# New order of work at the stage changes and in front of the recurrent block of a two-trunk transformer kernel

## The edit

The modulation sums become sixteen products with one column of output each, in one bank; one copy takes them, and it stands behind the root. The sums that were due at the second SwiGLU layer and at the shared K/V move to the shared K/V and to the third layer. A one-column root at the end of each SwiGLU, attention and expert stage is added. The first products of a stage use the high part of the operand alone, and those with the low part follow. The third SwiGLU layer's transposes, as those of all SwiGLU layers, use banks 0 to 3. In the recurrent block the order becomes: decay and rate products, k, r, the gate's hidden products, decay sums, v, the gate's second products.

```diff
 PROJ = [("qkv_a", 6, "act"), ("wo_a", 2, "dve"), ("kv_b", 4, "act"), ("q_b", 2, "act"), ("wo_b", 2, "dve"),
-        ("rwkv_r", 2, "act"), ("rwkv_k", 2, "act"), ("rwkv_v", 2, "act"),
         ("lora_w", 2, "dve"), ("lora_a", 2, "dve"),
+        ("rwkv_k", 2, "act"), ("rwkv_r", 2, "act"), ("rwkv_v", 2, "act"),
...
-MODS = ["mix_a", "q_a", "ffn1", "kv", "mix_b", "ffn3", "mix_r"]
+MODS = ["mix_a", "q_a", "kv", "ffn2", "mix_b", "ffn3", "mix_r"]
...
-        rE = [B[7], B[8], B[9]]
+        rE = [B[7], B[8], xt[:].rearrange("p (a b) c -> p a (b c)", a=TB)]
...
+        rW = wkx[:, 0:2 * D].rearrange("p (a b) -> p a b", a=TB)
...
+        def tr_bank(name, b):
+            return bank[b if name[:3] == "ffn" else 4 + b]
...
+        def rk_sum(h, j):
+            return bank[(5, 6, 7, 4)[2 * h + j]][:, :]
...
-                for b in range(4):
-                    mm(bank[4 + b][0:1, :], cst("upto", TB, SEQ)[:, 0, SEQ - 1:SEQ], mod_acc[r % 2][:, b * BANK:(b + 1) * BANK],
-                       signal=mod_pe)
+                for c in range(MODW // P):
+                    mm(bank[7][:, c:c + 1], mod_acc[r % 2].rearrange("p (m c) -> p c m", m=P)[:, c, :], cst("upto", TB, SEQ)[:, 0, SEQ - 1:SEQ],
+                       signal=mod_pe if c == MODW // P - 1 else None)
...
+                if name == "ffn2":
+                    wait_taken(pe, PROJ_AT["kv_b"] + 3)
                 pe.wait_ge(tr_src, n + 1)
                 for b in range(4):
-                    if name in MODS:
-                        pe.wait_ge(mod_take, 4 * MODS.index(name) + b + 1)
-                    elif n:
+                    if n and name not in MODS:
                         pe.wait_ge(tr_act if b < 2 else tr_dve, 2 * (n - 1) + b % 2 + 1)
+                    if name in MODS and b == 3:
+                        pe.wait_ge(mod_take, MODS.index(name) + 1)
                     for k in (2 * b, 2 * b + 1):
                         for h in range(TB):
                             c = (k % 2) * SEQ + h * P
-                            mm(bank[4 + b][:, c:c + P], src[:, h, k * P:(k + 1) * P], ident, transpose=True,
+                            mm(tr_bank(name, b)[:, c:c + P], src[:, h, k * P:(k + 1) * P], ident, transpose=True,
                                signal=tr_pe if k % 2 and h else None)
...
-                        if b == first:
-                            pe.wait_ge(xs_lo, 2 * SPLIT_NO[name] + u + 1)
                         pe.wait_ge(sp_lo, SPLIT_AT[name] + 2 * (b - first) + u + 1)
                         hi, w = [v.rearrange("p (k n) -> p k n", k=4) for v in (hi_units(u), ring_r[:, s, :])]
+                        if b == first and u == 0:
+                            for h in range(TB):
+                                t = slice(h * P, (h + 1) * P)
+                                for k in range(4):
+                                    o = bank[2 * (b % 2) + h][:, :]
+                                    mm(o, xt_r[:, k, t], hi[:, k, :], k == 0, False)
+                                    mm(o, xt_r[:, k, t], w[:, k, :], False, False)
+                            pe.wait_ge(xs_lo, 2 * SPLIT_NO[name] + 1)
+                            for h in range(TB):
+                                t = slice(h * P, (h + 1) * P)
+                                for k in range(4):
+                                    mm(bank[2 * (b % 2) + h][:, :], x_lo(k)[:, t], hi[:, k, :], False, False,
+                                       signal=w_free if h and k == 3 else None)
+                            pe.wait_ge(xs_lo, 2 * SPLIT_NO[name] + 2)
+                            continue
...
+            def first_gate(n, out, hi, w):
+                t = slice(0, P)
+                for k in range(KC):
+                    mm(out, hi[:, k, t], xt_r[:, k, :], k == 0, False)
+                    mm(out, w[:, k, t], xt_r[:, k, :], False, False)
+                for k in range(KC):
+                    if k % 4 == 0:
+                        pe.wait_ge(xs_lo, 2 * SPLIT_NO[f"ffn{n}"] + k // 4 + 1)
+                    mm(out, hi[:, k, t], x_lo(k), False, k == KC - 1)
...
+                        if s == 0 and c == 0 and w is wg:
+                            first_gate(n, bank[4 + q % 4][:, 0:SEQ], hi, w)
+                            continue
                         for k in range(KC):
-                            if s == 0 and c == 0 and w is wg and k == 4:
-                                pe.wait_ge(xs_lo, 2 * SPLIT_NO[f"ffn{n}"] + 2)
...
-                pe.wait_ge(xs_lo, 2 * SPLIT_NO[f"ffn{n}"] + 1 + n % 2)
...
+            def decay_and_rate():
+                s1, s2 = fetch(3), None
                 w1 = ring[:, s1, 0:512].rearrange("p (k n) -> p k n", k=KC)
                 a1 = ring[:, s1, 512:1024].rearrange("p (k n) -> p k n", k=KC)
+                hidden(0, bank[4][0:64, 0:SEQ], lambda k: w1[:, k, :])
+                hidden(1, bank[5][0:64, 0:SEQ], lambda k: a1[:, k, :])
+                pe.wait_ge(lo_act, 1)
+                expand("lora_w", lo[0:64, 0:SEQ], ring[0:64, s1, 1024:2048])
+                owed[0] += 1
+                s2 = fetch(1)
+                pe.wait_ge(lo_act, 2)
+                expand("lora_a", lo[0:64, SEQ:2 * SEQ], ring[0:64, s2, 0:1024])
+                owed[0] += 1
+            def gate_hidden():
+                s = fetch(1)
+                g1 = ring[:, s, 0:1280].rearrange("p (k n) -> p k n", k=KC)
+                hidden(4, bank[6][:, 0:SEQ], lambda k: g1[:, k, 0:P])
+                hidden(4, bank[7][0:32, 0:SEQ], lambda k: g1[:, k, P:P + 32])
+                owed[0] += 1
+            def decay_sums():
+                pe.wait_ge(rk_f, 1)
+                for h in range(TB):
                     for k in range(KC):
+                        mm(bank[4][:, 4 * k + 2 * h:4 * k + 2 * h + 2], rS[:, h, k * P:(k + 1) * P], cst("decay_of"),
+                           signal=rk_c if h and k == KC - 1 else None)
+                pe.wait_ge(lo_act, 4)
+                for h in range(TB):
                     for j in range(2):
+                        if h and j:
+                            pe.wait_ge(rk_f, 4)
+                        mm(rk_sum(h, j), cst("decay_upto"), rS[:, h, j * BANK:(j + 1) * BANK],
+                           signal=rk_c if h and j else None)
+            def gate_out():
+                s = fetch(2)
+                pe.wait_ge(rk_f, 12)
+                pe.wait_ge(rk_z, 5)
+                for n, (j, h) in enumerate(((0, 0), (0, 1), (1, 0), (1, 1))):
+                    o, t = bank[4 + n][:, :], slice(h * P, h * P + P)
+                    mm(o, lo[:, 2 * SEQ:3 * SEQ][:, t], ring[:, s, j * BANK:(j + 1) * BANK], True, False)
+                    mm(o, lo[0:32, 3 * SEQ:4 * SEQ][:, t], ring[0:32, s, D + j * BANK:D + (j + 1) * BANK], False, True,
+                       signal=lg_pe)
                 owed[0] += 1
...
+            decay_and_rate()
+            pe.wait_ge(xi_set, 3)
+            project("rwkv_k", tokens_of(xi[0]))
+            pe.wait_ge(xi_set, 4)
+            project("rwkv_r", tokens_of(xi[1]))
+            gate_hidden()
+            decay_sums()
+            pe.wait_ge(xi_set, 6)
+            project("rwkv_v", tokens_of(xi[1]))
+            gate_out()
...
             def mod_row(r):
-                for b in range(4):
-                    act.wait_ge(mod_pe, 4 * r + b + 1)
-                    if b == 0:
-                        act.wait_ge(mod_pe, 4 * r + 4)
-                    act.activation(mod_acc[r % 2][0:1, b * BANK:(b + 1) * BANK], bank[4 + b][0:1, :], ACT.Copy)\
-                       .then_inc(mod_take, 1)
-                act.wait_ge(mod_take, 4 * r + 4)
-                act.dma_start(mods[r:r + 1, :], mod_acc[r % 2][0:1, :]).then_inc(mod_out[r % 2], 16)
+                act.wait_ge(mod_pe, r + 1)
+                act.activation(mod_acc[r % 2][:, 0:MODW // P], bank[7][:, 0:MODW // P], ACT.Copy).then_inc(mod_take, 1)
+                act.wait_ge(mod_take, r + 1)
+                act.dma_start(mods[r].rearrange("(p c) -> p c", p=P), mod_acc[r % 2][:, 0:MODW // P])\
+                    .then_inc(mod_out[r % 2], 16)
+            def ready_sqrt():
+                act.activation(tiny(250, 1), ident[:, 0:1], ACT.Sqrt)
...
+            root(1)
             mod_row(0)
-            root(1)
...
-            mod_row(2)
             root(2)
             transposes("ffn1", xt_r, "ffn2_0")
             ffn(1)
             split(hi_proj(0), 2)
-            mod_row(3)
             root(3)
+            mod_row(2)
             transposes("kv", xt_r, "kv")
             take_split("kv_b", columns(K, V))
             transposes("k_b", KT)
             root(4)
             act.wait_ge(tr_pe, 4 * TRANS_AT["k_b"] + 4)
             ffn_first()
+            mod_row(3)
...
             act.wait_ge(rk_z, 1)
             act.activation(rS[:], rS[:], ACT.Sigmoid).then_inc(rk_f, 1)
             act.wait_ge(rk_z, 2)
             act.activation(rA[:], rA[:], ACT.Sigmoid).then_inc(rk_f, 1)
```

(113 more changed lines are left out.)

29 lines of the change are left out of this document (5 added, 24 removed).

## What the kernel has to compute

```python
def rmsnorm(x, g):
    xf = x.astype(jnp.float32)
    y = xf * lax.rsqrt(jnp.mean(xf * xf, axis=-1, keepdims=True) + RMS_EPS)
    return (y * g.astype(jnp.float32)).astype(x.dtype)
...
    mod = cs @ ada_w[l] + ada_b[l]
...
def rwkv7_time_mix(...):
    xx = jnp.pad(h, ((0, 0), (1, 0), (0, 0)))[:, :-1] - h
    xr, xw, xk, xv, xa, xg = [h + xx * mu[i] for i in range(6)]
    r, k, v = jnp.einsum('nbsd,nde->nbse', jnp.stack([xr, xk, xv]), w_rkv)
    w_log = -jnp.exp((-jax.nn.softplus(-(w0 + jnp.tanh(xw @ w1) @ w2)) - 0.5))
    a = jax.nn.sigmoid(a0 + (xa @ a1) @ a2)
    g = jax.nn.sigmoid(xg @ g1) @ g2
    kk = heads(k * k_k)
    kk = kk / jnp.maximum(jnp.sqrt(jnp.sum(kk * kk, -1, keepdims=True)), 1e-12)
    k = k * (1 + (a - 1) * k_a)
    y = wkv7_scan(rh, jnp.exp(heads(w_log)), kh, vh, -kk, kk * ah)
    bonus = (jnp.sum(rh * kh * r_k, -1, keepdims=True) * vh)
```

## Where the time went without the edit

| | before |
|---|---|
| measured, median of 3 runs | 2842.57 us (2830.61 to 2849.82) |
| the profiled execution: time, span | 2836.06 us, 2834.2 us |
| TensorE products busy | 2421.3 us (85%) |
| VectorE / ScalarE / GpSimd busy | 1432.9 / 704.3 / 879.8 us |
| mean granted clock of TensorE | 0.934 |
| 32 products of two columns each (`decay_of`), 1338.57 to 1343.2 | 4.64 us |
| 192 records of 128x512 products of r, k and v | 84.3 us |
| 8 records of the decay's or the rate's second product | 3.70 us |
| 32 records of the gate's first products | 7.29 us |

### One profiled run, no edit

The page is one execution under the profiler, slowest core; times in us unless marked ns, Lnnn a source line. Parts: engine busy times, 40 slices in busy tenths (PEclk is TensorE's granted clock), DMA queues, the critical chain, the costliest instruction groups (busy, mean ns, idle before and its releaser), DMA issues.

```text
span 2834.2 us, 40407 instructions
## 1 busy us (share of the span) xinstructions
PE 2421.3 (85%) x15976; PEld 1682.0 (59%) x15976; DVE 1432.9 (51%) x1927; ACT 704.3 (25%) x991; POOL 879.8 (31%) x520
## 2 busy tenths in 40 slices
PE   7998869987998889979885789989867868889885
PEld 6986649976997679934683433333356653334332
DVE  7876667876965478633764322212166561222213
ACT  3333423324333433312210111111123421111110
POOL 5888788888830068200242100000001000000000
PEclk9998879988999899989897999999988879999998
DMA  7765436765764156533102799999933129999995
GB/s 292 244 245 179 164 119 223 251 222 180 253 209 139 60 208 240 190 120 121 47 11 79 305 421 421 421 422 422 421 145 134 55 87 419 418 419 421 421 422 238
DMA packets 109860, 694.84 MB, mean 245 GB/s; under 512 B 14423, under 2 KB 15767, under 8 KB 34855
## 3 DMA queue, kind: packets, MB, share of 16 engines
q1 hardware_dynamic: 88704, 618.10, 55.9%
q0 software_dynamic: 21024, 74.99, 7.6%
q10 hardware_dynamic: 14, 0.06, 0.0%
HBM read 691.99 MB, written 1.11 MB: 245 GB/s over the span
## 4 chain that ended last, share of the span: by engine, by line
PE 48%; DMA 26%; DVE 9%; POOL 8%; issue 6%; ACT 2%; SPq 1%; POOLq 0%; DVEq 0%; ACTq 0%
PE bank L672 46%; DMA ring<-in_moe_wup 11%; DMA ring<-in_moe_wgate 11%; POOL wkx L2592 2%; DMA wkx<-in_ada_w 2%; PE bank L670 2%; POOL wkx L2596 2%; POOL wkx L2598 1%; DVE ring_r L1857 1%; POOL B L2592 1%; SPq L582 1%; POOL mix_t L2601 1%; POOL B L2604 0%; DMA B<-in_ada_w 0%; DMA const<-in_const 0%
## 5 line engine op out<-in xcount | busy, mean ns | idle before, releaser
L672 PE MATMUL bank<-ring,B 128*64 128x512 f32 (+1 forms) x3264 | 779.2, 597 | 114.7 <-DMA ring<-in_moe_wgate 69.0
L1857 DVE TENSOR_TENSOR ring_r<-ring,B_r 128x2048 fp32r<-128x2048 f32 x184 | 526.7, 2882 | 221.1 <-ACT B_r L1416 220.8
L672 PEld LDWEIGHTS bank<-ring,B 128*64 128x64 f32 (+1 forms) x3264 | 268.9, 140 | 582.5 <-issue 569.4
L672 PE MATMUL bank<-B_r 128*128 128x512 f32 (+1 forms) x1928 | 513.6, 353 | 17.6 <-DVE B L2100 9.7
L1416 ACT ACTIVATE B_r<-ring 128x2048 fp32r<-128x2048 f32 x184 | 347.0, 1908 | 318.2 <-PE bank L672 315.9
L672 PE MATMUL bank<-xt_r,B_r 128*128 128x256 f32 x1408 | 401.2, 285 | 24.5 <-issue 8.9
L672 PEld LDWEIGHTS bank<-B_r 128*128 128x128 f32 x1928 | 334.6, 194 | 111.1 <-issue 57.2
L672 PE MATMUL bank<-xt_r,ring_r 128*128 128x256 f32 x1408 | 399.2, 283 | 0.0
L672 PEld LDWEIGHTS bank<-xt_r,B_r 128*128 128x128 f32 x1408 | 269.1, 191 | 27.9 <-issue 24.5
L672 PEld LDWEIGHTS bank<-xt_r,ring_r 128*128 128x128 f32 x1408 | 270.5, 192 | 0.0
L670 PE MATMUL bank<-const,B 128*128 128x128 f32 x688 | 124.8, 345 | 144.6 <-issue 25.0
(11 more groups left out here) (334 smaller groups left out, 3052.2 us busy)
## 6 DMA issues: line engine op xcount, KB each, us to landing
ring<-in_moe_wgate SPq DMA_DIRECT2D x128, 1024.0 KB, 8.5
ring<-in_moe_wup SPq DMA_DIRECT2D x128, 1024.0 KB, 8.7
ring<-in_moe_wdown SPq DMA_DIRECT2D x128, 1024.0 KB, 9.9
ring<-in_ffn_w_gate SPq DMA_DIRECT2D x44, 1024.0 KB, 4.9
ring<-in_ffn_w_up SPq DMA_DIRECT2D x44, 1024.0 KB, 4.9
ring<-in_ffn_w_down SPq DMA_DIRECT2D x44, 1024.0 KB, 4.9
wkx<-in_ada_w POOLq DMA_DIRECT2D x72, 512.0 KB, 6.2
B<-in_ada_w POOLq DMA_DIRECT2D x24, 512.0 KB, 8.2
```

The lines of the kernel that those rows point to most:

```text
L672: ins = pe.matmul(out, lhsT, rhs, start=start, stop=stop, skip_group_check=True)
L1857: dve.tensor_tensor(ring_r[:, slot, :], ring[:, slot, :], f32(hi), ALU.subtract).then_inc(sp_lo, 1)
```

## A guess before measuring

A chain through all engines, not one engine, was taken to bound the changed stretches. Terms 16 + 4 - 4 - 4 + 3 + 18 + 13 = 46 us, of which 43 were taken: 2800 us, range 2781 to 2820 us.

## Timing with the edit

Faster: a run takes 1.5% less time than it did.

The changed kernel takes 2798.51 us (median of 4, 2789.01 to 2806.55) where the kernel before takes 2839.38 us (median of 4, 2830.61 to 2849.82). The ratio is 0.9853 with a 95% interval of 0.9818 to 0.9889, a gain of 42 us. One execution of the kernel before (4134.59 us) and one of an experiment (10223.71 us, the one with the low part awaited first) lay far outside all others; no ratio in this document counts them.

What follows compares the result with a forecast made beforehand.

Steps and rivals of the forecast that it cites:

- What bounds the time: In the changed stretches a chain through all engines sets the end; what leaves it is gained whole, expert stages merely shift.
- Row copy and table load: Row copy (2.03 us) and table load (1.28 us) leave the chain: 16 us at five changes, 4 us at second SwiGLU.
- The early roots: Root tables preloaded behind the experts and the last attention bring 3 us.
- The wait for GpSimd's row: Query transposes wait 11.3 us for GpSimd's second row, whose time stays, so about 4 us gained before are given back.
- The row at the third SwiGLU: The third SwiGLU gets a row of sixteen one-column products, costing some 4 us there.
- The first products: At stage starts, waits for the operand's low part (30.3 us in 8 waits, plus 3.54 us) shrink, gaining 18 us.
- The fear that the second weight unit's low part would take the wait over: Some of the first products' saved wait returns as a wait for the second weight unit's low part; 18 us counted.
- The recurrent block: VectorE's chain goes under the r and v projections; TensorE's work sets the end, 126 us against 139 us, gaining 13 us.
- The forecast's base of 106 us: TensorE's own work in the recurrent block, from 1228 to 1334 us, nearly all busy at a clock of 0.98.
- The strongest rival of the forecast: Low-rank opening waits and third SwiGLU's later row outweigh gains, first products wait for weights: near 2850 us; no separate chance.

## Review

### Why the prediction was right, and which steps missed

The main cause of the outcome is the order of work at the stage changes. With them alone the time fell to 0.9859 of the kernel before (0.9809 to 0.9908), and with all of the change to 0.9853 (0.9818 to 0.9889), 2798.51 us against 2839.38 us; with the recurrent block's order alone it fell to 0.9971 (0.9944 to 0.9999). The forecast was 2800 us, from a sum of 46 us of which 43 were taken. The total held, but in part by luck: a wait forecast as 4 us lost was a gain, the first products gave more than their 18 us, and against that 8 us in the K/V stretch and 17 us in the last attention were lost that no term had.

**What bounds the time.** That a chain through all engines sets the pace in the changed stretches, so that what leaves it is gained whole, held in the sum up to the last attention, though not in the K/V stretch (below). The lead was 46 us where the recurrence begins (first copies at 1368.5 and 1322.2 us), and 48 us when the last attention began. The expert stage did merely shift, as forecast: 534.4 us before and 535.6 us after.

**Row copy and table load, 16 us at five stage changes plus 4 us at the second SwiGLU.** The total was about right, the places were not. With the four row products, their copies in front of the root and no early roots put back into the changed kernel, the way from the first mixer to the recurrent block took 974.1 us, against 949.2 to 960.2 us in three others (the changed kernel, the same without its early roots, the same with the recurrent block in its old order), 14 to 25 us. Against the changed kernel's trace, the stretches that end at the five stage changes lost 2.6, 2.8, -0.5, 0.0 and 5.7 us by it, where the forecast had 3.2 us at each; 4.3 us more came in front of the query transposes, where the forecast let the gain be given back. The reading of the 1.28 us table load was right as far as it went: it was on the chain, because the row's copy held ScalarE up in front of it. Once the copy stood behind the root, and with no early root, the load ended 9.5 us ahead of the root by itself.

**The early roots, 3 us.** They brought nothing. The changed kernel without them took 2783.63 us; its last SwiGLU took 199.9 us (200.6 with them) and its way from the recurrent block to the recurrence 138.5 us (138.5). The stretch behind the recurrent mixer, from its output's transposes to the first expert stage's, was 43.0 us before and 43.1 us in the changed kernel.

**The wait for GpSimd's row, 4 us given back at the query transposes.** This step of the forecast failed: it read the wait as one for GpSimd's second row, at the query transposes, and let it take 4 us back. The 11.3 us wait was for the third row, at the second SwiGLU; the chain of waits of the kernel before shows it ending there, with the row's products on TensorE and the row's copy behind it:

```profile
400.47 1.27 POOL B L2604
401.76 0.02 POOLq L2583
...
401.97 0.03 POOLq L2606
402.04 5.42 PE bank L672 x8
407.48 0.02 ACTq L1378
407.54 2.03 ACT B L1379 x4
```

The change moves that row to the K/V stage and so takes the wait away. With the rows at their old places in the otherwise changed kernel it came back as 25.9 us. Instead of a loss of 4 us the stretch in front of the second SwiGLU gained 9.1 us (53.4 to 44.3), and 16 us in the two kernels where it took 37.4 us (without the early roots, and with the recurrent block in its old order), as there VectorE's last additions and squares met less of GpSimd's work (6.5 and 6.4 us against 11.9 us).

**The row at the third SwiGLU, 4 us lost.** The stretch from the K/V's key transposes to that SwiGLU's grew from 10.6 to 11.5 us, so 1 us. The row itself cost some 3 us there: in the otherwise changed kernel with the rows at their old places that stretch took 8.7 us. But the K/V stretch in front of it grew from 55.2 to 62.9 us, which was not foreseen: VectorE's rotation of the keys now falls together with GpSimd's row work, and took 15.6 us instead of 4.6 us.

**The first products, 18 us.** The forecast was right in kind, and too small. With the first products of each stage waiting for the operand's low part again, the way from the first mixer to the recurrent block took 978.6 us, 18 to 29 us longer than the 949.2 to 960.2 us of the same three kernels, and the time was 2817.69 us. The fear that the second weight unit's low part would take the wait over was right in part: that kind of wait stayed at 26 us (25.7 before) while the wait for the operand fell from 30.3 to 2.0 us. What was missed is the clock: in the last SwiGLU's first ten us TensorE was granted 0.50 before, and 0.69 and 1.00 after.

**The recurrent block, 13 us.** 10.9 us in the traces (149.4 to 138.5). With the new order of the block as the only change the stretch fell from 149.4 to 139.8 us. The mechanism was right: the 33 us VectorE chain went under the projections and TensorE's own work became the end. The forecast's base of 106 us, nearly all of it busy, holds too, though the row shown for it ends at 1313 us: in the 21 us behind it TensorE was busy 21.00 us at a clock of 1.00. The stretch of TensorE's work was forecast as 126 us and was 127.9 us (1192.85 to 1320.78), as the first 32 products of the low-rank opening took 9.5 us at a granted clock of 0.74, where the same 32 took 7.1 us in the kernel before. The strongest rival of the forecast, that the waits of this opening and the row at the third SwiGLU would eat the gain and end near 2850 us, did not come true: that row cost some 3 us, and the stretch with the opening became 10.9 us shorter.

**What the sum lacked.** In the profiled execution 17 us of the lead were lost in the last attention, at a granted clock of 0.50. Without them the profiled spans would differ by 48 us. What brings this on is open. The order of the recurrent block alone had none of it (44.0 us), the stage changes alone little (48.2 us); with the whole change but no early roots the same attention took 44.0 us, and with no early roots and the old form of the row 58.8 us. So none of these parts decides it. One thing tells all eight traces apart: the moment at which the clock fell to 0.50 at the attention's start, counted from ScalarE's first copy of the transposed keys. Read from windows of 0.25 us, it fell after 7.7 to 7.8 us in the kernel before, with the recurrent order alone and without the early roots, and rose again 6.8 us later; after 7.2 us with the stage changes alone, and rose 10.2 us later; and after 7.9 to 8.1 us in the other four, where it stayed down for 31 to 44 us. The first of these two windows is of the kernel before, the second of the changed one:

```profile
2221.60:2228.40 6.80, 5.67 (x29) 4.16 (x25) 3.37 (x20) 2.83 (x13) 0.00 (x0) 0.50 0.00 0
```

```profile
2173.90:2218.30 44.40, 43.27 (x213) 36.39 (x209) 18.43 (x82) 15.86 (x62) 0.00 (x0) 0.50 0.00 1
```

TensorE's code of the attention is the same in all eight, and the moments differ by less than 1 us. So chance between executions is the likely reading, but it is not shown: the changed kernel's four executions lie at 2789 and 2792 and at 2805 and 2807 us, a distance of about the size of the loss. More traces of one kernel would be needed to settle it, and to tell whether the moment is the cause.

### What to carry to other kernels

At a stage change, put on the waiting engine's queue first what the chain needs, and behind it what only has to be done at some time: the copy of the row cost its 2 us and the table load because it stood ahead of the root. Start a stage with the products whose operands exist, since this saves the wait and some of the slow clock after it. Before a wait on a background engine is put to a place, look in the chain for the place. Judge small parts by stretches of the traces, as whole executions of one kernel were 20 us apart, but with care: the same code took 949.2 and 960.2 us between the same two points, so parts of a few us need more than one trace of each kernel.

### What the runs showed of the hardware

**Half the clock under full load.** In the changed kernel's last attention TensorE was busy 40.00 of 40 us and was granted 0.50, 1.2 of its 2.4 GHz. The 10 us in front of it look alike in both kernels (busy 5.07 and 5.08 of 10 us, clock 0.82 and 0.83); what differs is that the fall to 0.50 came 0.3 us later against the work in the changed kernel (8.06 us behind the first copy of the keys, and 7.72 us before). The Trainium skill says in "TensorE: Matmul & The Clock Gate", section "What's actually happening", that the throttled state is the default and activity releases it; this stretch does not agree, with full activity and no release for 40 us. The clock at the start of the last SwiGLU does agree: it was back at full speed sooner where TensorE had more to do in the first 10 us, busy 3.98 and 4.35 of 5 us at 0.69 and then 1.00, against 2.34 and 3.19 at 0.77 and then 0.57 with the low part awaited first.

**VectorE held by GpSimd.** VectorE's rotation of the keys has twelve products of 128x128 elements. Each takes 0.28 us alone; beside GpSimd's products they took up to 2.5 us. Timelines of the changed kernel, first VectorE, then GpSimd:

```profile
650.13 1.98 DVE L1997 TENSOR_TENSOR small<-B,const 128x128 f32<-128x128 f32 x1
652.14 1.87 DVE L1998 TENSOR_TENSOR B<-small 128x128 f32<-128x128 f32 x1
653.93 0.28 DVE L1999 TENSOR_TENSOR B<-small 128x128 f32<-128x128 f32 x1
654.25 2.31 DVE L1994 TENSOR_TENSOR small<-B,const 128x128 f32<-128x128 f32 x1
```

```profile
650.02 1.95 POOL L2657 TENSOR_TENSOR wkx<-wkx,small_s 128x1024 f32<-128x1024 f32 x1
651.92 1.94 POOL L2657 TENSOR_TENSOR B<-B,small_s 128x1024 f32<-128x1024 f32 x1
654.04 2.37 POOL L2661 TENSOR_TENSOR wkx<-wkx,B 128x1024 f32<-128x1024 f32 x1 [0.18 <-POOL B L2657]
```

Each long VectorE product ends with the GpSimd product that began just before it, and the short one fell in the pause between two of them. The Trainium skill says in "SBUF — State Buffer", section "Terms", that the two engines share a port pair that one of them holds for a whole instruction while the other is blocked; these rows agree. In the kernel before, the same rotation fell into a pause in which GpSimd waited for its transfer (3.81 us in front of its products at 673.23), and eleven of its twelve products took 0.28 or 0.29 us. So work moved in time by the change met other work: the rotation took 15.6 us instead of 4.6 us, and the K/V stretch grew by 7.7 us. The squares in front of the second SwiGLU show the same, with 1.5 to 2.0 us each beside GpSimd's products in the changed kernel and 0.69 to 1.03 us in two traces of the same code.
